# Moving the additions of squared chunks from TensorE to GpSimd ahead of two norms

## The chip, the cores and the metric

The kernel runs on one core of a Trainium2 chip. That core has five engines with queues of their own: TensorE (matrix products, PE in the rows; its weight loads are PEld), VectorE (DVE), ScalarE (ACT), GpSimd (POOL) and SyncE (SP, here only a DMA queue). The metric is the device time of one launch in microseconds; a smaller number is better. The time before is 1886.0 us, the median of three runs (1885.96 to 1886.27).

## The reference, cut to what matters

Three transformer blocks run one after another over 512 tokens of width 1024: one block with block-sparse attention, a convolution and a gated feed-forward part, and two more with other mixers. Before each mixer, before each feed-forward part and at the very end stands an RMS norm. The code below is the reference's, with what the change does not reach left out.

```
def rms_norm(x, g):
    y = x * rsqrt(mean(x * x, axis=-1) + 1e-6)
    return y * g

h = first_block(x)                  # ends in rms_norm(h, final_norm_g)
for layer in range(2):
    x = x + mixer[layer](rms_norm(x, attn_norm[layer]))
    x = x + conv_ffn(rms_norm(x, ffn_norm[layer]))
return rms_norm(x, final_norm)
```

Where the first block ends, two norms follow each other: its final norm and the attention norm of the next layer. The kernel treats them as a pair. The last norm, number 7 in the kernel, is the result.

## The kernel before, in words

The activations lie transposed in `xT`: eight chunks of 128 features by 512 tokens. All weights are cut into slabs of 128x2048 numbers that pass through two slots each of `raw`, `w_hi` and `w_lo`: SP loads a slab, ScalarE casts it into the high part (`split`, L810 and L934), VectorE subtracts to get the low part (L1156 and L1290), and TensorE multiplies high by high, high by low and low by high (L404 to L406). One slab of the feature-major kind is 8 chunks times 2 halves times 3 products, 48 matmuls of 128x512. The phases follow each other in every queue in the order in which the code is written; semaphores named in `SEMS` join the queues, and their counts are fixed numbers worked out from tables such as `SUMS` and `LATE`.

A norm needs the sum of the squares over all 1024 features. ScalarE squares the chunks one by one into `tmp` (L823; for the pair twice each, L881 and L882, the second time with the first norm's gain). A matmul with a matrix of ones then sums over the 128 partitions and copies the result to all of them. Eight chunks can be summed by eight such matmuls into one bank of PSUM, or be added first, by GpSimd, so that one matmul is left. The norms 1, 4, 5 and 6 take the second way (`add_squares`, `late_sum`). The pair takes a mix: GpSimd adds six chunks of each of its two sums, and TensorE takes the total and the two last chunks of each (L708, six matmuls). Norm 7 takes the first way (L450, eight matmuls, two of them after each of the output slabs 1 and 2 of `down3`, four after slab 3).

The pair stands where `down1` (the down projection of the first block) ends and `in2` (the input projection of the next layer) begins. `in2` is computed on values that are not yet divided by the root; the root is multiplied in when a result leaves PSUM. Its slab 0 has one half only. Behind the six sums ScalarE and VectorE work out both roots by turns (`roots_twice`, L888 to L897, and L1555, L1557), and only then VectorE evicts slab 0 (L1570 to L1576) and subtracts the low part of slab 2 (L1156). VectorE takes its instructions in order, so slab 2's low part stands behind the whole chain of the roots.

Norm 7 stands at the end of the program: the last slab of `down3`, the addition to `xT` (L1196), the two last squares, the sums, the root (L827, L830), eight multiplications (L1182) and the stores.

Of the kernel before, what the change touches and what calls it, by code (L numbers as in the profile page):

```python
# [32 lines left out]
DC = D // P  # L33
# [24 lines left out]
BASE, PAIR = {}, {}  # L58
# [29 lines left out]
    _l += _k  # L88


LATE = {1: 0, 4: 1, 5: 2, 6: 3}
AFREE = {1: 0, 4: 1, 6: 2}
SUMS = {0: 1, 1: 2, 2: 8, 4: 9, 5: 10, 6: 11, 7: 19}
NORM = {0: 0, 1: 1, 2: 2, 4: 3, 5: 4, 6: 5, 7: 6}
ROOT = {0: 1, 1: 2, 4: 3, 5: 4, 6: 5, 7: 6}
UPDATE = {"out1": 0, "down1": 1, "norm2": 2, "out2": 3, "down2": 4, "out3": 5, "down3": 6, "norm7": 7}
# [97 lines left out]
def build(nc, weights, vectors, x_in, positions, bias_rows, buckets, uk, uv,  # L194
# [4 lines left out]
    with ctx:  # L199
# [6 lines left out]
        a_hi = sb("a_hi", [P, DC, S], F32R)  # L206
        a_lo = sb("a_lo", [P, DC, S], F32R)
# [3 lines left out]
        tmp = sb("tmp", [P, 6, S])  # L211
# [9 lines left out]
        ones, ident, rotm = sq_f[:, 0, :], sq_f[:, 1, :], sq_f[:, 2, :]  # L221
# [33 lines left out]
        ps = ctx.enter_context(nc.psum_tensor("ps", [P, 8, 512], F32))  # L255
        BX, BT, BO = 3, 4, 6
# [59 lines left out]
        @block.gpsimd  # L316
        def _(pool):
            def wait(name, value):
                pool.wait_ge(sem[name], value)

            pool.dma_start(ring1[:, 0:2, :].rearrange("p a b -> p (a b)")[:, 0:520], ramp
                           ).then_inc(sem["pos_in"], 16)
            pool.dma_start(ring1[:, 2, :].bitcast(I32), positions.to_broadcast([P, S])).then_inc(sem["pos_in"], 16)
            pool.dma_start(bb[:, :], bias_rows).then_inc(sem["bias_in"], 16)
            pool.dma_start(oh[:, :], buckets).then_inc(sem["bias_in"], 16)


            pool.wait_ge(sem["brow_ev"], 2)
            pool.dma_start(rows_dram, brow[:, :]).then_inc(sem["rows_out"], 16)
            pool.wait_ge(sem["rows_out"], 16)  # L330
            for h in range(HEADS):
                mirrored = bass.AP(tensor=rows_dram.tensor, offset=h * 640, ap=[[1, P], [1, S]])
                pool.dma_start(bias_t[:, h, :], mirrored).then_inc(sem["bias_out"], 16)

            def add_squares(k):

                for c in range(1, DC):
                    wait("sq", DC * NORM[k] + c + 1)
                    if c > 1:
                        wait("acc", 7 * LATE[k] + c - 1)  # L340
                    nc.gpsimd.tensor_tensor(tmp[:, 3, :], tmp[:, 0, :] if c == 1 else tmp[:, 3, :],  # L341
                                            tmp[:, c % 2, :], ALU.add).then_inc(sem["acc"], 1)

            add_squares(1)
            for c in range(1, 6):
                for squares_in, first, total, name in (("sq", 0, 3, "acc2"), ("sq3", 2, 5, "acc3")):
                    wait(squares_in, c + 1 + (DC * NORM[2] if name == "acc2" else 0))
                    if c > 1:
                        wait(name, c - 1)
                    step = 2 if name == "acc3" else 1  # L350
                    nc.gpsimd.tensor_tensor(tmp[:, total, :], tmp[:, first if c == 1 else total, :],
                                            tmp[:, first + step * (c % 2), :], ALU.add).then_inc(sem[name], 1)
            wait("fg_dve", 4)
            pool.dma_start(decay_dram, fg[:, 2, :]).then_inc(sem["fg_out"], 16)
            wait("fg_out", 16)
            for h in range(HEADS):
                row = bass.AP(tensor=decay_dram.tensor, offset=h * S, ap=[[0, P], [1, S]])
                pool.dma_start(ncb[:, h, :], row).then_inc(sem["nc_in"], 16)
            wait("nc_in", 16 * HEADS)
            wait("cq_ev", 1)  # L360
            for u in runs_of(2)[1]:
                if u.m >= 2:
                    wait("taken", 2 * (u.n - 2) + 2)
                a = 2 + (2 * u.m) % 4
                for lane in range(2):
                    h = 2 * u.p + lane
                    nc.gpsimd.tensor_scalar(tmp[:, a + lane, 0:u.w], ncb[:, h, 0:u.w],
                                            cq_t[:, u.qt, h:h + 1], None, ALU.add).then_inc(sem["age"], 1)
                wait("age", 2 * u.m + 2)
                own = tmp[:, a:a + 2, u.w - P:u.w]  # L370
                nc.gpsimd.tensor_tensor(own, own, tri_b.unsqueeze(1).to_broadcast([P, 2, P]), ALU.add
                                        ).then_inc(sem["dec"], 1)

            add_squares(4)
            add_squares(5)
            wait("slab", BASE["in3"])
            pool.dma_start(wuk[:, :, :], uk).then_inc(sem["l3_in"], 16)
            pool.dma_start(wuv[:, :], uv).then_inc(sem["l3_in"], 16)
            wait("qkv", QKV["in3"] + 9)
            pool.dma_start(v3[1:P, :, :], v_plain[0:P - 1, :, :]).then_inc(sem["v_shift"], 16)  # L380
            pool.dma_start(v3[0:1, 1:QT, :], v_plain[P - 1:P, 0:QT - 1, :]).then_inc(sem["v_shift"], 16)
            add_squares(6)

        @block.tensor
        def _(pe):
            def wait(name, value):
                pe.wait_ge(sem[name], value)

            def slab_waits(n, o):

                wait("wlo", n + 1)
                if o >= 2:
                    wait(*BANK_FREE[o - 2])
# [31 lines left out]
            def project(name, j, fill=None, halves=(0, 1), tokens=False):  # L425
                n, o = BASE[name] + j, PAIR[name] + j
                slab_waits(n, o)
                bank = 2 * (o % 2)
                if tokens:
                    last = token_major(n % 2, bank)  # L430
                else:
                    last = feature_major(n % 2, bank, a_hi, a_lo, 0, DC, True, True, fill, halves)
                last.then_inc(sem["slab"], 1)
# [13 lines left out]

            def norm_sum(k, c):
                wait("sq", DC * NORM[k] + c + 1)
                pe.matmul(ps[:, BT, :], ones, tmp[:, c % 2, :], start=c == 0,  # L450
                          stop=c == DC - 1).then_inc(sem["sums"], 1)

            def out_half(name, j, k0, fill=lambda k: None):
# [44 lines left out]
            def ffn_down(name, f, k):  # L498
                for p in range(4):
                    k0 = 0  # L500
                    for t, nk in enumerate(DOWN_K):
                        n = BASE[name] + 3 * p + t
                        o = PAIR[name] + p
                        wait("wlo", n + 1)
                        if t == 0:
                            wait(*BANK_FREE[o - 2])
                        fill = (lambda c: wait("hlo", FC * f + c + 1)) if p == 0 else None
                        feature_major(n % 2, 2 * (o % 2), h_hi, h_lo, k0, nk, t == 0, t == 2,
                                      fill).then_inc(sem["slab"], 1)
                        k0 += nk  # L510
                    if p and k == 7:
                        norm_sum(k, 2 * p - 2)
                        norm_sum(k, 2 * p - 1)
                if k == 7:
                    norm_sum(k, 6)
                    norm_sum(k, 7)

# [181 lines left out]
            pe.matmul(ps[:, 6, 0:2], sq_f[0:HD, 0, :], small[0:HD, 0:2], start=True,  # L699
                      stop=True).then_inc(sem["lam_mm"], 1)  # L700
            project("in2", 0, in_fill("norm3"), halves=(0,))
            wait("acc2", 5)
            wait("acc3", 5)
            wait("sq", DC * NORM[2] + DC)
            wait("sq3", DC)
            for bank, tiles in ((BT, (3, 0, 1)), (BT + 1, (5, 2, 4))):
                for k, part in enumerate(tiles):
                    pe.matmul(ps[:, bank, :], ones, tmp[:, part, :], start=k == 0, stop=k == 2  # L708
                              ).then_inc(sem["sums"], 1)
            for j in range(1, 6):  # L710
                project("in2", j, tokens=j >= 5)
                if j == 4:
                    wait("r23_dve", 2)
                    wait("lam_act", 1)
                    token_rows(r23)
                    wait("fg_dve", 4)
                    for t in range(QT):
                        m = pe.transpose(ps[:, 7, t * 8:t * 8 + 8], fg[:, 1, t * P:(t + 1) * P],
                                         sq_f[0:HEADS, 1, 0:HEADS])
                    m.then_inc(sem["cq_mm"], 1)  # L720
                if j >= 2:
                    for r in (2 * (j - 2), 2 * (j - 2) + 1):
                        wait("qkv", QKV["in2"] + j)
                        rotate(2, r, 8 + r)
# [1158 lines left out]
```

## Time and profile before

| | before |
|---|---|
| median of three runs | 1886.0 us (1885.96 to 1886.27) |
| profiled execution, first to last instruction (its span) | 1884.8 us |
| TensorE matmul busy | 1816.9 us (96% of the span) |
| VectorE, ScalarE, GpSimd busy | 1096.8, 744.1, 123.8 us |
| mean granted TensorE clock | 0.992 of full speed |

The profiled execution is one more execution of the same program; of its own time the page gives the span, and the runs' median is 1.2 us above it. Times in rows count from the span's start. A row of the timeline gives start, duration, engine, source line, operation and, in brackets, how long the engine was idle before it and what released it. Matmuls overlap, so the distance from one start to the next is what a matmul costs.

### The profile page before, as it was taken

To read this page: it belongs to the slowest core of one execution; us is meant where nothing else is said; L and a number is where in the kernel's file an instruction comes from. 1 tells how busy PE (TensorE), PEld (TensorE's weight loads), DVE (VectorE), ACT (ScalarE), POOL (GpSimd) and SP (SyncE) were. 2 spreads that over 40 slices of the span, in tenths; PEclk is the share of its full clock that TensorE was granted. 3 is DMA by queue.
4 is the path that set the end of the run, shared out by engine and by line. 5 is a ranking of instruction groups with operands and counts; after the bars stand their busy time and mean duration, and the time that the engine had idled before them with its cause. 6 is when DMAs were issued, how large, how long until landed. Compare 5 with 4: busy or idle time off the path is not lost.

```text
span 1884.8 us, 23384 instructions
## 1 busy us (share of the span) xinstructions
PE 1816.9 (96%) x8886; PEld 1456.1 (77%) x8886; DVE 1096.8 (58%) x1637; ACT 744.1 (39%) x1057; POOL 123.8 (7%) x116
## 2 busy tenths in 40 slices
PE   5997999999999999989999999999998999999998
PEld 4884788888887787768888888877855788888886
DVE  5999444444333666544777662357997367667322
ACT  4226533333323235444454442222256354454321
POOL 0100100000011101631000000100000100000000
PEclk9999999999999999989999999999999999999999
DMA  4420132222233311102322223322210122322321
GB/s 157 157 90 23 46 111 89 95 106 89 90 112 112 134 68 55 58 23 89 112 89 101 99 89 112 110 102 90 90 46 1 65 93 91 110 89 90 110 91 66
DMA packets 25895, 167.29 MB, mean 89 GB/s; under 512 B 3131, under 2 KB 3259, under 8 KB 6753
## 3 DMA queue, kind: packets, MB, share of 16 engines
q1 hardware_dynamic: 23328, 158.83, 24.3%
q0 software_dynamic: 1920, 6.42, 1.2%
q8 instruction: 50, 0.82, 0.2%
q10 hardware_dynamic: 576, 1.05, 0.2%
q14 instruction: 21, 0.17, 0.0%
HBM read 163.10 MB, written 2.13 MB: 88 GB/s over the span
## 4 chain that ended last, share of the span: by engine, by line
PE 90%; DVE 6%; ACT 2%; issue 1%; DMA 0%; DVEq 0%; SPq 0%; ACTq 0%
PE ps L404 26%; PE ps L405 26%; PE ps L406 26%; PE ps L574 2%; PE ps L553 2%; PE ps L603 1%; DVE ring L1397 1%; ACT ring L957 1%; PE ps L419 1%; PE ps L418 1%; PE ps L417 1%; DVE w_lo L1156 1%; PE ps L639 1%; DVE ring L1389 1%; PE ps L522 1%
## 5 line engine op out<-in xcount | busy, mean ns | idle before, releaser
L404 PE MATMUL ps<-a_hi,w_hi 128*128 128x512 f32 x1616 | 636.7, 394 | 8.2 <-DVE a_lo L1162 3.8
L405 PE MATMUL ps<-a_lo,w_hi 128*128 128x512 f32 x1616 | 629.6, 390 | 0.0
L406 PE MATMUL ps<-a_hi,w_lo 128*128 128x512 f32 x1616 | 629.6, 390 | 0.0
L404 PEld LDWEIGHTS ps<-a_hi,w_hi 128*128 128x128 f32 x1616 | 303.7, 188 | 84.1 <-issue 17.2
L405 PEld LDWEIGHTS ps<-a_lo,w_hi 128*128 128x128 f32 x1616 | 303.8, 188 | 64.3 <-issue 2.4
L406 PEld LDWEIGHTS ps<-a_hi,w_lo 128*128 128x128 f32 x1616 | 303.7, 188 | 63.8
L1156 DVE TENSOR_TENSOR w_lo<-raw,w_hi 128x2048 fp32r<-128x2048 f32 x82 | 192.1, 2343 | 228.2 <-ACT w_hi L810 228.1
L810 ACT CAST w_hi<-raw 128x2048 fp32r<-128x2048 f32 x82 | 156.1, 1903 | 331.2 <-PE ps L406 288.2
L404 PE MATMUL ps<-h_hi,w_hi 128*128 128x512 f32 x528 | 206.2, 391 | 0.0
L406 PE MATMUL ps<-h_hi,w_lo 128*128 128x512 f32 x528 | 205.4, 389 | 0.0
L405 PE MATMUL ps<-h_lo,w_hi 128*128 128x512 f32 x528 | 205.4, 389 | 0.0
L1250 DVE TENSOR_TENSOR tmp<-ps,tmp 128x512 f32<-128x512 f32 x66 | 45.6, 691 | 175.1 <-PE ps L406 158.2
L1301 DVE SCALAR_TENSOR_TENSOR tmp<-tmp,vec 128x510 f32<-128x510 f32 (+1 forms) x176 | 120.0, 744 | 0.0
L404 PEld LDWEIGHTS ps<-h_hi,w_hi 128*128 128x128 f32 x528 | 99.1, 188 | 21.1 <-issue 0.5
L405 PEld LDWEIGHTS ps<-h_lo,w_hi 128*128 128x128 f32 x528 | 99.1, 188 | 21.0 <-issue 0.5
L406 PEld LDWEIGHTS ps<-h_hi,w_lo 128*128 128x128 f32 x528 | 99.1, 188 | 20.6
L1290 DVE TENSOR_TENSOR w_lo<-raw,w_hi 128x2048 fp32r<-128x2048 f32 x44 | 100.9, 2293 | 21.7 <-ACT w_hi L934 19.8
L934 ACT CAST w_hi<-raw 128x2048 fp32r<-128x2048 f32 x44 | 84.2, 1914 | 47.1 <-PE ps L406 47.0
L957 ACT ACTIVATE ring<-ring,stat 128x128 f32<-128x128 f32 (+3 forms) x128 | 70.9, 555 | 68.8 <-DVE stat L1389 68.8
L947 ACT ACTIVATE tmp<-tmp 128x512 f32<-128x512 f32 x44 | 27.8, 632 | 157.6 <-DVE tmp L1301 157.6
L574 PE MATMUL ps<-sq_f,ring 128*128 128x128 f32 x360 | 60.7, 297 | 27.9 <-ACT pT L977 22.9
L341 POOL TENSOR_TENSOR tmp<-tmp 128x512 f32<-128x512 f32 x28 | 36.8, 1315 | 735.4 <-ACT tmp L823 733.7
(226 smaller groups left out, 1988.2 us busy)
## 6 DMA issues: line engine op xcount, KB each, us to landing
raw<-weights_dram SPq DMA_DIRECT2D x148, 1024.0 KB, 4.9
bias_t<-bias_rows_scratch POOLq DMA_DIRECT2D x8, 256.0 KB, 4.5
ncb<-decay_rows_scratch POOLq DMA_DIRECT2D x8, 256.0 KB, 5.3
out_dram<-xT SPq DMA_DIRECT2D x8, 256.0 KB, 2.0
xT<-x_in_dram ACTq DMA_DIRECT2D x4, 256.0 KB, 6.8
xT<-x_in_dram SPq DMA_DIRECT2D x4, 256.0 KB, 9.5
v<-pT POOLq DMA_DIRECT2D x1, 1016.0 KB, 6.6
vec<-vectors_dram SPq DMA_DIRECT2D x1, 282.5 KB, 3.9
```

Source lines behind the costliest of these rows:

```text
L404: pe.matmul(dst, wh, hi[:, k0 + k, :], start=start and k == 0, stop=False)
L405: pe.matmul(dst, wh, lo[:, k0 + k, :], start=False, stop=False)
L406: last = pe.matmul(dst, wl, hi[:, k0 + k, :], start=False, stop=stop and k == nk - 1)
L553: m = pe.matmul(lane_scores(u, lane), qq, kk, start=True, stop=u.kind != "sb")
L574: m = pe.transpose(ps[:, BT + lane, b * P:(b + 1) * P], e[:, b * P:(b + 1) * P], ident)
L810: A.copy(w_hi[:, n % 2, :], raw[:, n % 2, :]).then_inc(sem["whi"], 1)
L934: A.copy(w_hi[:, n % 2, :], raw[:, n % 2, :]).then_inc(sem["whi"], 1)
L957: A.activation(e, e, ACT.Exp, bias=stat[:, slot, 0:1], scale=-1.0, accum_out=stat[:, slot, 1:2]).then_inc(sem["ex"], 1)
L1156: Vv.tensor_tensor(w_lo[:, n % 2, :], raw[:, n % 2, :], w_hi[:, n % 2, :].bitcast(F32), ALU.subtract).then_inc(sem["wlo"], 1)
L1250: Vv.tensor_tensor(tmp[:, first, :], ps[:, bank + first, :], tmp[:, 5, :], ALU.mult).then_inc(sem["evg"], 1)
L1290: Vv.tensor_tensor(w_lo[:, n % 2, :], raw[:, n % 2, :], w_hi[:, n % 2, :].bitcast(F32), ALU.subtract).then_inc(sem["wlo"], 1)
L1301: step = Vv.scalar_tensor_tensor(out=to, in0=tmp[:, g, 0:S - lag], scalar=w, in1=to, op0=ALU.mult, op1=ALU.add)
```

## The change

GpSimd now adds all eight chunks of both sums of the pair (seven additions each instead of five), so two matmuls are left of six. These two no longer stand between slab 0 and slab 1 of `in2`: TensorE does the first four chunks of slab 1, then the two sums, then the other four chunks. For norm 7 GpSimd adds chunks 0 to 5 (five additions), and TensorE takes this total and chunks 6 and 7, three matmuls behind the last slab, and none between the slabs. The squares of norm 7 now wait for GpSimd's additions in place of TensorE's sums. The instructions of VectorE, ScalarE and SP and their order stay as they are.

```diff
-LATE = {1: 0, 4: 1, 5: 2, 6: 3}
+LATE = {1: 0, 4: 1, 5: 2, 6: 3, 7: 4}
-SUMS = {0: 1, 1: 2, 2: 8, 4: 9, 5: 10, 6: 11, 7: 19}
+SUMS = {0: 1, 1: 2, 2: 4, 4: 5, 5: 6, 6: 7, 7: 10}
...
-            def add_squares(k):
-                for c in range(1, DC):
+            def add_squares(k, count=DC):
+                for c in range(1, count):
...
             add_squares(1)
-            for c in range(1, 6):
+            for c in range(1, DC):
                 for squares_in, first, total, name in (("sq", 0, 3, "acc2"), ("sq3", 2, 5, "acc3")):
...
             add_squares(6)
+            add_squares(7, DC - 2)
...
-                pe.matmul(ps[:, BT, :], ones, tmp[:, c % 2, :], start=c == 0,
+                pe.matmul(ps[:, BT, :], ones, tmp[:, c % 2, :], start=False,
                           stop=c == DC - 1).then_inc(sem["sums"], 1)
...
-                    if p and k == 7:
-                        norm_sum(k, 2 * p - 2)
-                        norm_sum(k, 2 * p - 1)
                 if k == 7:
+                    wait("acc", 7 * LATE[k] + DC - 3)
+                    pe.matmul(ps[:, BT, :], ones, tmp[:, 3, :], start=True, stop=False).then_inc(sem["sums"], 1)
                     norm_sum(k, 6)
                     norm_sum(k, 7)
...
             project("in2", 0, in_fill("norm3"), halves=(0,))
-            wait("acc2", 5)
-            wait("acc3", 5)
-            wait("sq", DC * NORM[2] + DC)
-            wait("sq3", DC)
-            for bank, tiles in ((BT, (3, 0, 1)), (BT + 1, (5, 2, 4))):
-                for k, part in enumerate(tiles):
-                    pe.matmul(ps[:, bank, :], ones, tmp[:, part, :], start=k == 0, stop=k == 2
-                              ).then_inc(sem["sums"], 1)
+            n, o = BASE["in2"] + 1, PAIR["in2"] + 1
+            slab_waits(n, o)
+            feature_major(n % 2, 2 * (o % 2), a_hi, a_lo, 0, 4, True, False)
+            for bank, total, name in ((BT, 3, "acc2"), (BT + 1, 5, "acc3")):
+                wait(name, DC - 1)
+                pe.matmul(ps[:, bank, :], ones, tmp[:, total, :], start=True, stop=True
+                          ).then_inc(sem["sums"], 1)
+            feature_major(n % 2, 2 * (o % 2), a_hi, a_lo, 4, 4, False, True, at=4).then_inc(sem["slab"], 1)
             for j in range(1, 6):
-                project("in2", j, tokens=j >= 5)
+                if j > 1:
+                    project("in2", j, tokens=j >= 5)
```

Here is TensorE's queue at the start of `in2` in the kernel before, from the last product of slab 0 on. The products with `a_hi,w_hi` that wait are the first of slab 1 (it waits for `s_wlo`, the low part) and of slab 2 (it waits for `s_wlo` and for slab 0's eviction, `s_qkv`); `tmp,sq_f` are the sums.

```order
L406 MATMUL ps<-a_hi,w_lo 128x512
L708 MATMUL ps<-tmp,sq_f 128x512 [waits s_sq,s_sq3,s_acc3,s_acc2]
L708 MATMUL ps<-tmp,sq_f 128x512 x5
L404 MATMUL ps<-a_hi,w_hi 128x512 [waits s_x,s_wlo]
L405 MATMUL ps<-a_lo,w_hi 128x512
...
L404 MATMUL ps<-a_hi,w_hi 128x512 [waits s_qkv,s_wlo]
```

The same stretch of TensorE's queue in the changed kernel, whose line numbers are one higher there:

```order
L407 MATMUL ps<-a_hi,w_lo 128x512
L405 MATMUL ps<-a_hi,w_hi 128x512 [waits s_x,s_wlo]
L406 MATMUL ps<-a_lo,w_hi 128x512
...
L707 MATMUL ps<-tmp,sq_f 128x512 [waits s_acc2]
L707 MATMUL ps<-tmp,sq_f 128x512 [waits s_acc3]
L405 MATMUL ps<-a_hi,w_hi 128x512
...
L405 MATMUL ps<-a_hi,w_hi 128x512 [waits s_qkv,s_wlo]
```

Slab 1 now begins where the sums began, and the sums stand 24 matmuls later.

The end of TensorE's queue in the kernel before, in `down3`; the products `h_hi,w_hi` that wait are the first of the output slabs 2 and 3:

```order
L450 MATMUL ps<-tmp,sq_f 128x512 [waits s_sq] x2
L404 MATMUL ps<-h_hi,w_hi 128x512 [waits s_x,s_wlo]
...
L450 MATMUL ps<-tmp,sq_f 128x512 [waits s_sq] x2
L404 MATMUL ps<-h_hi,w_hi 128x512 [waits s_x,s_wlo]
...
L450 MATMUL ps<-tmp,sq_f 128x512 [waits s_sq] x4
L199 UNCONDITIONAL_BRANCH
```

And in the changed kernel, from the last product of slab 3 on:

```order
L406 MATMUL ps<-h_lo,w_hi 128x512
L407 MATMUL ps<-h_hi,w_lo 128x512
L514 MATMUL ps<-tmp,sq_f 128x512 [waits s_acc]
L451 MATMUL ps<-tmp,sq_f 128x512 [waits s_sq] x2
L199 UNCONDITIONAL_BRANCH
```

Both pairs of sums between the slabs are gone, and one matmul has taken the place of two behind the last slab.

## Rows read from the trace of the kernel before

**Rows 1.** The page's busy time of each engine, share of the span, instructions.
```profile
PE 1816.9 (96%) x8886; PEld 1456.1 (77%) x8886; DVE 1096.8 (58%) x1637; ACT 744.1 (39%) x1057; POOL 123.8 (7%) x116
```

**Rows 2.** What PE waited for: us in total, times, longest us.
```profile
PE ps L574 <- ACT pT L977: 22.9, 20, 4.1
PE ps L404 <- DVE a_lo L1162: 3.8, 1, 3.8
PE ps L404 <- DVE w_lo L1156: 0.7, 1, 0.7
```

**Rows 3.** Timeline of PE: sums, first product of slab 1, of slab 2.
```profile
604.53 5.31 PE L708 MATMUL ps<-tmp,sq_f 128*128 128x512 f32 x12
609.28 0.79 PE L404 MATMUL ps<-a_hi,w_hi 128*128 128x512 f32 x1
...
620.61 0.39 PE L404 MATMUL ps<-a_hi,w_hi 128*128 128x512 f32 x1
```

**Rows 4.** Timeline of DVE: low parts of a `down1` slab, `in2` slabs 1, 2.
```profile
574.99 2.54 DVE L1156 TENSOR_TENSOR w_lo<-raw,w_hi 128x2048 fp32r<-128x2048 f32 x1 [3.26 <-ACT w_hi L810]
...
604.90 2.29 DVE L1156 TENSOR_TENSOR w_lo<-raw,w_hi 128x2048 fp32r<-128x2048 f32 x1 [3.26 <-ACT w_hi L810]
...
616.54 2.27 DVE L1156 TENSOR_TENSOR w_lo<-raw,w_hi 128x2048 fp32r<-128x2048 f32 x1
```

**Rows 5.** Timeline of POOL in `down1`, and what line 351 took, min/median/max ns.
```profile
571.49 7.18 POOL L351 TENSOR_TENSOR tmp<-tmp 128x512 f32<-128x512 f32 x4 [22.73 <-ACT tmp L881]
...
L351 POOL TENSOR_TENSOR tmp<-tmp x10: 1287/1298/3341, 512.8 to 575.3; 128x512 f32<-128x512 f32 x10
```

**Rows 6.** Timeline of ACT: squares in `down1` (slabs 2, 3), first root.
```profile
570.79 0.62 ACT L881 ACTIVATE tmp<-xT 128x512 f32<-128x512 f32 x1
...
600.71 0.61 ACT L881 ACTIVATE tmp<-xT 128x512 f32<-128x512 f32 x1
...
609.88 0.69 ACT L888 ACTIVATE tmp<-ps,vec 128x512 f32<-128x512 f32 x1 [5.01 <-PE ps L708]
```

**Rows 7.** A low part that PE waited for: DVE's and PE's timeline.
```profile
214.31 2.29 DVE L1156 TENSOR_TENSOR w_lo<-raw,w_hi 128x2048 fp32r<-128x2048 f32 x1 [2.50 <-ACT w_hi L810]
...
216.66 0.50 PE L404 MATMUL ps<-a_hi,w_hi 128*128 128x512 f32 x1 [0.73 <-DVE w_lo L1156]
```

**Rows 8.** Slab 0's half: us, busy PE PEld DVE ACT POOL, PEclk, DMA.
```profile
598.95:604.53 5.58, 5.58 (x26) 4.61 (x25) 2.50 (x4) 5.06 (x7) 0.00 (x0) 1.00 0.05 15
```

**Rows 9.** Timeline of DVE: additions to `xT` behind the four slabs of `down3`.
```profile
1778.71 1.28 DVE L1196 TENSOR_TENSOR xT<-xT,ps 128x512 f32<-128x512 f32 x2 [3.87 <-PE ps L406]
...
1808.64 1.28 DVE L1196 TENSOR_TENSOR xT<-xT,ps 128x512 f32<-128x512 f32 x2 [3.88 <-PE ps L406]
...
1840.33 1.28 DVE L1196 TENSOR_TENSOR xT<-xT,ps 128x512 f32<-128x512 f32 x2 [3.88 <-PE ps L406]
...
1872.03 1.28 DVE L1196 TENSOR_TENSOR xT<-xT,ps 128x512 f32<-128x512 f32 x2 [14.76 <-PE ps L406]
```

**Rows 10.** Timeline of ACT: squares of norm 7 behind slab 0, slab 3.
```profile
1779.43 1.23 ACT L823 ACTIVATE tmp<-xT 128x512 f32<-128x512 f32 x2 [6.92 <-DVE xT L1196]
...
1872.94 0.63 ACT L823 ACTIVATE tmp<-xT 128x512 f32<-128x512 f32 x1 [18.00 <-PE ps L450]
1873.80 0.63 ACT L823 ACTIVATE tmp<-xT 128x512 f32<-128x512 f32 x1 [0.23 <-PE ps L450]
```

**Rows 11.** Timeline of PE: three pauses in the attention phases.
```profile
810.15 0.44 PE L603 MATMUL ps<-pT,v 128*64 128x128 f32 x4 [2.04 <-issue]
...
822.81 1.09 PE L574 MATMUL ps<-sq_f,ring 128*128 128x128 f32 x4 [2.23 <-ACT pT L977]
...
1417.09 0.66 PE L574 MATMUL ps<-sq_f,ring 128*128 128x128 f32 x2 [4.06 <-ACT pT L977]
```

**Rows 12.** Windows behind two of these pauses; columns as in rows 8.
```profile
811.90:815.20 3.30, 3.30 (x17) 1.76 (x15) 2.47 (x9) 2.20 (x8) 3.22 (x4) 0.50 0.53 223
815.30:817.00 1.70, 1.70 (x22) 1.49 (x20) 1.34 (x4) 0.47 (x2) 1.70 (x2) 1.00 0.00 0
...
1416.00:1420.00 4.00, 2.91 (x16) 2.28 (x18) 3.96 (x10) 2.50 (x10) 0.00 (x0) 0.50 0.00 0
1420.00:1422.70 2.70, 2.70 (x11) 1.62 (x10) 1.40 (x7) 1.76 (x7) 0.00 (x0) 0.50 0.00 0
```

## The prediction, made before the changed kernel ran

> **What bounds the kernel now.** I read the page's busy times first: TensorE is busy 96% of the span, twice as long as any engine but VectorE [rows 1]. Then the list of TensorE's waits: it waits at any length only in the attention phases and once at the start; for a low part of a slab it waited once, 0.7 us [rows 2]. So outside attention every matmul taken out is worth its time, as long as nothing that TensorE meets next is late. Then the timelines of the two places that the change touches. At the start of `in2` TensorE runs without a pause: slab 0's half, six sums from 604.53, slab 1, and slab 2 at 620.61 [rows 3]. But beside it two low parts come just in time. VectorE subtracts slab 1's from 604.90 to 607.19, after slab 0's half has ended, and slab 2's from 616.54 to 618.81, 1.8 us ahead of its use [rows 3, 4]. The six sums are what covers the first, and they start the chain of roots behind which the second stands. In `down3` the timeline shows no such neighbour.
>
> **The change at the end of the program.** Between the additions behind slabs 0 and 1 of `down3` lie 29.93 us for 132 matmuls, 0.2267 us each; between the next two pairs lie 31.69 and 31.70 us, with the same products and two sums [rows 9]. The sums cost 1.76 and 1.77 us; both go: -3.53 us. ScalarE's squares, which waited for these sums, then come earlier, and so do the casts and low parts behind them. The five additions on GpSimd take about 1.3 us each [rows 5], and the last two follow the squares behind the addition at 1840.33, some 27 us ahead of their use behind the one at 1872.03. The cover is the whole slab; were it gone, one addition of 1.3 us would be on the path.
>
> Behind the last slab one sum stands in place of two. The squares of chunks 6 and 7 start 0.91 and 1.77 us after the addition, each held by a sum of TensorE; behind slab 0, where nothing holds them, the first starts after 0.72 and both take 1.23 [rows 9, 10]. Unheld, the second would end 1.95 us after the addition in place of 2.40: 0.45 us earlier. The last matmul then meets the one of chunk 6 before it, 0.88 long (half of 1.76), so that not all of it counts. I take -0.3, between 0 and -0.45. This place: -3.8 us.
>
> **The change at the start of `in2`.** I follow TensorE on the clock of the trace before.
> 1. Slab 0's half ends at 604.53 and slab 1 is next. Its low part starts at 604.90. GpSimd now adds beside it. Slab 2 of `down1` shows the same place: squares from 570.79, GpSimd from 571.49, low part from 574.99 and 2.54 long; now the squares start at 600.71 and the low part at 604.90, the same offsets within 0.02 [rows 4, 5, 6]. So it ends at 604.90 + 2.54 = 607.44. Without the meeting it would be 2.29; a whole addition of 1.30 ahead of it would make it 3.59. I take the row with the same offsets.
> 2. TensorE started 0.06 after the low part that it waited for (216.66 against 214.31 + 2.29) [rows 7]: 607.50. It has paused 2.97 us, and this eats most of what the four sums save.
> 3. Four chunks of slab 1 are 24 matmuls; slab 0's half, also 24 after a short break, took 5.58 [rows 8]. The sums start at 613.08.
> 4. GpSimd's last four additions take 7.18 from 0.70 after the squares begin [rows 5, 6], and end at 608.6. TensorE finds them done; the cover is 4.5 us.
> 5. The six sums and slab 1 took 620.61 - 604.53 = 16.08, and 48 matmuls at 0.2267 are 10.88, so six sums cost 5.20, one 0.87. Two end at 614.81.
> 6. The first root started at 609.88, 0.15 after the six sums' end at 609.73 [rows 3, 6]; now 614.96, so 5.08 us later. Nothing in the chain waits for anything else, so slab 2's low part, which ended at 618.81, ends at 623.89. Behind it in VectorE's queue stand the evictions of slab 1 and slab 3's low part, which have all of slab 2's 10.9 us.
> 7. TensorE has ended slab 1 at 614.81 + 5.44 = 620.25 and pauses 3.70 us, to 623.95. Slab 2 began at 620.61: 3.34 later, and 0.14 for a start after a break (5.58 less 5.44). This place: +3.5 us.
>
> Two places together: -3.8 + 3.5 = -0.3 us. The moved sums lose what the removed ones save.
>
> **TensorE's clock.** Two new pauses, 2.97 and 3.70 us, stand between dense products. Before, three pauses of 2.04 to 4.06 us with thin work around them [rows 11] were followed by half the granted clock, 1.2 in place of 2.4 GHz: for 3.4 us behind the first, where TensorE then was busy throughout, and for 6.7 us or more behind the last, where it had more gaps [rows 12]. No row shows a pause of that length inside dense products. Dense work of 3.4 us at half the clock loses 1.7 us, of 6.8 us 3.4; the lower end is nothing. I go by the row with dense work behind it, 1.7 for a fall, and take one fall, after the longer pause, as likeliest. The Trainium skill, "TensorE: Matmul & The Clock Gate", section "Why this matters for your kernels", tells authors to leave no gaps between bursts of matmuls, or the clock goes back to half. The rows above agree for thin work; by that rule the sum would have a fall at least at the longer pause, +1.4 us, without it -0.3.
>
> The Trainium skill, "SBUF — State Buffer", section "Who interferes with whom", says that a VectorE instruction with two inputs in SBUF and a GpSimd one that reads SBUF block each other whole, whichever came first. By its worst case step 1 would end 1.05 us later. The row with the same offsets shows 0.25, and an addition of 3341 ns beside a median of 1298 [rows 5] for the other side.
>
> **Sum.** -3.8 + 3.5 + 1.7 = +1.4 us against the profiled execution's 1884.8, so a span of 1886.2. The runs' median is 1.2 above the span, and I carry the difference over: 1886.0 + 1.3 (before rounding) = 1887.3 us.
>
> **The rivals.**
> - No fall of the clock: -0.3, 1885.7 us. For it: each pause is short and the work around it dense. Against: all pauses of 2 us or more in the rows were followed by one.
> - Both pauses are followed by a short fall: +3.4 - 0.3 = +3.1, 1889.1 us. A fall in the first pause delays the sums, the roots and slab 2 alike, so it counts in full.
> - Slower than before: the falls are long ones, as behind the pause at 1417, and after both pauses: 2 x 3.4 - 0.3 = +6.5, 1892.5 us. It decides from about 8.2 us of half clock on (3.8 us over before is 0.2%, the least that a measurement of this kernel can tell from no change). Against it: dense work follows both pauses, and the half clock in rows 12 ended soon where that was so.
> - Faster: slab 2's low part is not held by the roots and slab 1's is there in time, so that the four sums of the pair, 4 x 0.87 = 3.5, are saved as well: -7.3, 1878.7 us. For it: TensorE waited for a low part only once [rows 2]. Against it: the times in rows 4, and VectorE's fixed order.
> - The additions on GpSimd come too late and the sums wait for them: the change would then move the work without freeing TensorE. It needs 4.5 us more than rows 5 show, and costs what it exceeds that by.
>
> **How the numbers follow.** One fall 0.44, none 0.24, two short ones 0.18, long ones or late additions 0.09, the faster case 0.05. One fall's own range is 1886.9 to 1888.6, from the bounds of step 1 (-0.25 and +1.05) and of the tail (-0.15 and +0.3). The 8-in-10 range reaches from no fall with both bounds on the good side (1885.7 - 0.4 = 1885.3) and as much again for carrying the span over to the runs (1884.9) up to two short falls with 0.7 over, half of step 1's and the tail's upper bounds (1889.8). Within 0.2% (1882.2 to 1889.8) lie the first two, most of the third and part of the fourth: same 0.83, slower 0.12, faster 0.05.
>
> **What would show it.** Right: two pauses of TensorE in front of slabs 1 and 2 of `in2`, near 3.0 and 3.7 us, both released by low parts; 29.9 us between all additions of `down3`; slab 2 about 3.5 us later or, with falls, more. The granted clock behind the two pauses tells the first three cases apart. Wrong: a pause at the sums, released by GpSimd; no pause in front of slab 2; or a gain in `down3` well away from 3.5 us.

## The result, and the profile after

The changed kernel takes 1888.09 us, the median of 20 runs (1886.74 to 1891.43); the kernel before, run beside it, 1886.05 (1884.14 to 1887.20). The ratio is 1.0014, with a 95% interval of 1.0008 to 1.0021: 2.0 us slower by the medians (2.6 by the ratio), within the 0.2% that I had called no change, and inside the range of 1884.9 to 1889.8. The interval leaves out 1, so the loss is small but measured. The runs of the changed kernel spread over 4.7 us, those of the kernel before over 3.1.

The profiled execution has a span of 1888.7 us, 3.9 above that of before. The 20 runs fall into two groups, 13 from 1886.7 to 1888.5 us and seven from 1890.4 to 1891.4, all seven at a mean granted clock of 0.989, and the profiled execution, whose own time was 1890.5, is one of the seven. All pieces below are of this execution; of the larger group there is no trace.

First the start of `in2`. The timeline of TensorE shows the first products of slabs 1 and 2 and the two sums, with the pauses ahead of them in brackets; below it are VectorE's low parts of both slabs, GpSimd's last four additions, and the first root on ScalarE (start, duration, engine, line, operation).

```profile
607.45 0.63 PE L405 MATMUL ps<-a_hi,w_hi 128*128 128x512 f32 x1 [2.82 <-DVE w_lo L1157]
614.65 1.88 PE L707 MATMUL ps<-tmp,sq_f 128*128 128x512 f32 x4
625.56 0.80 PE L405 MATMUL ps<-a_hi,w_hi 128*128 128x512 f32 x1 [3.53 <-DVE w_lo L1157]
```
```profile
604.85 2.54 DVE L1157 TENSOR_TENSOR w_lo<-raw,w_hi 128x2048 fp32r<-128x2048 f32 x1 [3.26 <-ACT w_hi L811]
...
623.23 2.27 DVE L1157 TENSOR_TENSOR w_lo<-raw,w_hi 128x2048 fp32r<-128x2048 f32 x1
```
```profile
601.35 7.18 POOL L351 TENSOR_TENSOR tmp<-tmp 128x512 f32<-128x512 f32 x4 [22.72 <-ACT tmp L882]
```
```profile
616.57 0.69 ACT L889 ACTIVATE tmp<-ps,vec 128x512 f32<-128x512 f32 x1 [11.75 <-PE ps L707]
```

They answer to [rows 3 to 6]. Both new pauses are there, both released by a low part, and nothing waits for GpSimd: its last addition ends at 608.53, and the sums begin at 614.65. The low part of slab 1 took 2.54 us, as in [rows 4]. The list of TensorE's waits gives the same in one line where before it had one wait of 0.7 us [rows 2]:

```profile
PE ps L405 <- DVE w_lo L1157: 7.1, 3, 3.5
```

From where the next product would have started (0.2267 us after the last start, 604.24 and 621.63) the pauses are 2.98 and 3.70 us long, as against 2.97 and 3.70 in the prediction; the brackets count from the end of the last product and so show less.

From slab 1's start to the sums 7.20 us pass, and not the 5.58 of [rows 8]. The windows (stretch, length, busy times of PE, PEld, DVE, ACT and POOL, the granted clock, DMA) say why: the clock stands at half for over 3 us behind the first pause and for over 6.5 us around the end of the second.

```profile
607.80:611.00 3.20, 3.20 (x9) 2.48 (x8) 0.00 (x0) 0.00 (x0) 0.73 (x1) 0.50 0.69 238
611.20:614.60 3.40, 3.40 (x16) 2.80 (x15) 0.00 (x0) 0.00 (x0) 0.00 (x0) 1.00 0.14 60
624.90:631.40 6.50, 5.84 (x14) 4.64 (x15) 5.94 (x6) 2.27 (x2) 0.00 (x0) 0.50 0.59 183
631.70:640.00 8.30, 8.30 (x37) 6.69 (x36) 1.77 (x3) 0.35 (x1) 4.81 (x9) 1.00 0.58 213
```

Then the end of the program: VectorE's additions behind the four slabs of `down3` and the start of its last multiplications, and ScalarE's last two squares.

```profile
1786.33 1.28 DVE L1197 TENSOR_TENSOR xT<-xT,ps 128x512 f32<-128x512 f32 x2 [3.87 <-PE ps L407]
...
1816.25 1.29 DVE L1197 TENSOR_TENSOR xT<-xT,ps 128x512 f32<-128x512 f32 x2 [3.87 <-PE ps L407]
...
1846.17 1.28 DVE L1197 TENSOR_TENSOR xT<-xT,ps 128x512 f32<-128x512 f32 x2 [3.87 <-PE ps L407]
...
1876.10 1.29 DVE L1197 TENSOR_TENSOR xT<-xT,ps 128x512 f32<-128x512 f32 x2 [14.76 <-PE ps L407]
1880.90 5.39 DVE L1183 SCALAR_TENSOR_TENSOR xT<-xT,vec,tmp 128x512 f32<-128x512 f32 x8 [3.52 <-ACT tmp L831]
```
```profile
1876.82 1.23 ACT L824 ACTIVATE tmp<-xT 128x512 f32<-128x512 f32 x2 [17.80 <-DVE xT L1197]
```

All three distances are now 29.92 or 29.93 us, where [rows 9] had two of 31.7, and the squares run unheld as behind slab 0 in [rows 10].

The 3.9 us between the two spans, piece by piece. Slab 2 of `in2` starts at 625.56 and not at 620.61 [rows 3], 4.95 later, or 5.0 with the 0.05 by which this trace is ahead at the start of `in2`: 3.4 for its late low part and 1.6 (7.20 less 5.58) for the first fall of the clock. Slab 2 itself takes 13.83 us up to the first product behind it, and 10.88 before; another 2.95 came with the second fall. Here is that product, first before, then in the changed kernel:

```profile
631.49 1.88 PE L522 MATMUL ps<-qk,sq_f 128*128 128x512 f32 x4
639.39 1.88 PE L522 MATMUL ps<-qk,sq_f 128*128 128x512 f32 x4
```

So slab 2 ends 7.90 later. The addition behind slab 0 of `down3` is 7.62 later (1786.33 against 1778.71), so 0.28 is won back on the way. Between the slabs 3.55 are won back: the last addition is 4.07 later. The tail from there to the start of the multiplications is 4.80 us; before it was 5.00, as the row below shows (with 1872.03 of [rows 9]), so 0.2 are won. 7.90 - 0.28 - 3.55 - 0.2 = 3.9.

```profile
1877.03 5.39 DVE L1182 SCALAR_TENSOR_TENSOR xT<-xT,vec,tmp 128x512 f32<-128x512 f32 x8 [3.72 <-ACT tmp L830]
```

### The profile page after: what moved, and what is told of

Its sections match the earlier page's. It is cut to its first block, busy times and chain, and to the rows that moved or that the text cites. A ratio compares the mean times of both kernels' runs of the same rounds, so it can differ in the third digit from the quotient of the medians.

```text
span 1888.7 us, 23363 instructions
## 1 busy us (share of the span) xinstructions
PE 1815.0 (96%) x8868; PEld 1457.1 (77%) x8868; DVE 1098.7 (58%) x1637; ACT 743.9 (39%) x1057; POOL 137.4 (7%) x125
## 4 chain that ended last, share of the span: by engine, by line
PE 89%; DVE 6%; ACT 3%; issue 1%; DMA 0%; DVEq 0%; SPq 0%; ACTq 0%
PE ps L405 26%; PE ps L406 25%; PE ps L407 25%; PE ps L574 2%; PE ps L553 1%; PE ps L603 1%; DVE ring L1398 1%; ACT ring L958 1%; DVE w_lo L1157 1%; PE ps L420 1%; PE ps L419 1%; PE ps L418 1%; PE ps L639 1%; DVE ring L1390 1%; PE ps L522 1%
## 5 line engine op out<-in xcount | busy, mean ns | idle before, releaser
L341 POOL TENSOR_TENSOR tmp<-tmp 128x512 f32<-128x512 f32 x33 | 43.3, 1313 | 1058.4 <-ACT tmp L824 1056.3
```

## The experiments

Two theories stood against each other at first. Mine: the end gains 3.75 us, the pair's place loses 3.4 by two late low parts, and the falls of the clock behind the two pauses come on top. The rival: the falls only go along with the pauses, and the loss lies elsewhere. Each diff is against the changed kernel. The times are medians of five or more runs; the kernel before stood at 1885.8 beside them.

**Norm 7 alone.** The pair keeps its six sums, with their waits, ahead of slab 1 as in the kernel before.

```diff
-SUMS = {0: 1, 1: 2, 2: 4, 4: 5, 5: 6, 6: 7, 7: 10}
+SUMS = {0: 1, 1: 2, 2: 8, 4: 9, 5: 10, 6: 11, 7: 14}
...
-            for c in range(1, DC):
+            for c in range(1, 6):
...
-            n, o = BASE["in2"] + 1, PAIR["in2"] + 1
-            slab_waits(n, o)
...
+            wait("acc2", 5)
+            wait("acc3", 5)
...
+            for bank, tiles in ((BT, (3, 0, 1)), (BT + 1, (5, 2, 4))):
+                for k, part in enumerate(tiles):
...
```

> Norm 7 alone is changed; the pair of norms keeps its six sums ahead of slab 1 of in2. Theory (the end gains, the pair's place loses, the clock falls come on top): 29.9 us between all additions of down3, the tail 0.2 shorter, no new pause in in2: 3.75 us less than before, 1882.3 us, ratio 0.998. Rival (the sums between the slabs were partly hidden, the change of the pair holds the gain): 1885 us or more.

It took 1882.63 us (1880.81 to 1885.31), ratio 0.9983 (0.9974 to 0.9992): 3.2 us less. Between 600 and 640 us TensorE has no wait, as before, and the additions in `down3` stand 29.92 us apart, so that all three distances together are 3.56 us shorter. The end's gain is shown; the 3.75 us expected lie inside the interval, which reaches from 1.5 to 4.9.

**The pair alone.** Norm 7 keeps its eight sums.

```diff
-LATE = {1: 0, 4: 1, 5: 2, 6: 3, 7: 4}
+LATE = {1: 0, 4: 1, 5: 2, 6: 3}
...
-SUMS = {0: 1, 1: 2, 2: 4, 4: 5, 5: 6, 6: 7, 7: 10}
+SUMS = {0: 1, 1: 2, 2: 4, 4: 5, 5: 6, 6: 7, 7: 15}
...
-            add_squares(7, DC - 2)
...
+                    if p and k == 7:
+                        norm_sum(k, 2 * p - 2)
+                        norm_sum(k, 2 * p - 1)
```

> The pair alone is changed; norm 7 keeps its eight sums. Theory: slab 2 of in2 3.4 us later plus the falls of the clock behind two pauses, 1 to 5 us: 1890.5 to 1894, middle 1891.8 us, with a spread of over 3 us between runs. Rival (the pair's place costs nothing and the end loses): 1886 us or less.

It took 1893.90 us (1890.10 to 1895.52), ratio 1.0036 (1.0022 to 1.0050): 8.1 us by the medians, 6.8 by the ratio, which its few runs leave wide. The list of TensorE's waits between 600 and 640 us has this one row, and the kernel before has none there:

```profile
PE ps L404 <- DVE w_lo L1157: 6.4, 2, 3.5
```

So the pair's place is a loss of more than the 3.4 us that the low parts are late: even the fastest of the five runs is 4.3 above the kernel before. The loss of 8.1 and the gain of 3.2 do not add up to the 2.0 of the whole change. The profiled executions of this kernel and of the changed one have falls of the same length behind both pauses, and their times, 1894.27 and 1890.52 us, are 3.75 apart, which is what the end gains. So the rest lies in the medians, of five runs here and of 20 there; that they hold long falls in different shares is likely, but not shown.

**Both pauses filled.** The waits stay; TensorE works through matmuls whose result nobody reads while it would stand.

```diff
+            for _ in range(3):
+                pe.matmul(ps[:, 7, :], ones, cosT[:, :], start=True, stop=True)
             n, o = BASE["in2"] + 1, PAIR["in2"] + 1
             slab_waits(n, o)
...
             for j in range(1, 6):
+                if j == 2:
+                    for _ in range(4):
+                        pe.matmul(ps[:, 7, :], ones, cosT[:, :], start=True, stop=True)
```

> The changed kernel with matmuls whose result nobody reads in both pauses: three of ones with cosT (2.6 us) ahead of slab 1's wait and four (3.5 us) ahead of slab 2's. The waits stay as long as they were. Theory (2.3 us of the 2.0 us loss are falls of the clock that follow the pauses): clock 1.00 from 604 to 640 us, time 1885.6 us with a spread under 1 us. Rival (the falls are only seen there and cost nothing, the late low parts are all of it): still 1888 us, or more by the matmuls added.

It took 1885.84 us (1884.45 to 1886.62), ratio 1.0000 (0.9991 to 1.0009). The windows from the first filler to 640 us stand at the full clock:

```profile
603.90:623.30 19.40, 19.16 (x67) 12.16 (x65) 7.94 (x11) 7.50 (x12) 4.09 (x2) 1.00 0.16 55
623.40:640.00 16.60, 16.60 (x69) 13.06 (x70) 11.53 (x11) 3.51 (x2) 4.81 (x9) 1.00 0.64 214
```

Useless work added, and the time falls by 2.25 us; the slowest of these 11 runs is faster than the fastest of the 20 with the pauses open (1886.74). This settles it: without the falls the two places cancel, as the sum of -0.3 had it, and what the change costs is the clock. The spread goes down too, from 4.7 us to 2.2, which is not the less than 1 that I had expected.

**One pause filled at a time.** The first kernel has only the three matmuls ahead of slab 1 (below), the second only the four ahead of slab 2.

```diff
+            for _ in range(3):
+                pe.matmul(ps[:, 7, :], ones, cosT[:, :], start=True, stop=True)
```

> The changed kernel with three unread matmuls in the first pause alone. Theory (each fall is brought by its own pause): no fall at 608, the second fall stays: 1885.8 plus 1.7 to 2.7, so 1887.5 to 1888.5 us. Rival (the second fall comes from the first pause too, as two pauses close to each other): both falls gone, 1885.8 us.

> The changed kernel with four unread matmuls in the second pause alone. Theory: the first fall stays in some runs, the second is gone: 1885.8 plus 0 to 1.7, so 1885.8 to 1887.5 us. Rival (the first pause costs nothing, the second all): 1885.8 us in all runs.

With the first pause filled it took 1886.91 us (1885.78 to 1887.89), with the second 1886.59 (1885.41 to 1888.67); the ratios are 1.0006 (0.9997 to 1.0015) and 1.0007 (0.9998 to 1.0016). Here are the windows behind the pause that was left, of the first kernel and of the second:

```profile
604.00:612.70 8.70, 8.46 (x32) 5.66 (x31) 2.55 (x1) 0.55 (x1) 4.27 (x2) 1.00 0.36 122
623.80:626.50 2.70, 2.70 (x7) 2.15 (x8) 2.14 (x2) 1.52 (x1) 0.00 (x0) 0.54 0.63 170
627.50:640.00 12.50, 12.50 (x53) 9.65 (x52) 6.40 (x8) 1.90 (x1) 4.83 (x9) 1.00 0.62 207
```
```profile
606.80:609.50 2.70, 2.70 (x7) 2.12 (x8) 0.00 (x0) 0.00 (x0) 1.00 (x1) 0.50 0.65 170
610.20:640.00 29.80, 29.70 (x116) 21.48 (x116) 15.81 (x18) 10.74 (x12) 4.83 (x9) 1.00 0.35 118
```

In these traces each pause brings its own fall, and a filled one brings none: the rival that the second fall comes from the first pause is gone. In both kernels the fall was a short one. By the medians the second fall costs 1.1 us and the first 0.8, above 1885.84. That is smaller than the intervals, and the kernel with the first pause filled came out under its expected 1887.5 to 1888.5. The rival that the first pause costs nothing wanted 1885.8 us in all runs; three of the 11 runs with the second pause filled are at 1888.1 to 1888.7.

The traces show more. On the spot the second fall costs 1.7 us (slab 2 takes 12.61 in place of 10.88) and the first 1.4 (slab 1's first half takes 6.97 in place of 5.58). But against the kernel with both pauses filled, each of these two traces wins 1.2 us back before `down3`: they are later by 1.90 and 1.20 us behind slab 2, and by 0.73 and 0.01 at the first addition of `down3`. They win most of it in an attention phase (the first is 0.9 later at 832 us), where the clock falls in the kernel before as well [rows 12]. There the second fall is long in the trace with both filled (first row) and short in the one with the first filled (last two rows):

```profile
825.00:831.70 6.70, 5.99 (x30) 4.44 (x30) 3.28 (x8) 4.54 (x12) 0.00 (x0) 0.50 0.01 4
828.90:832.10 3.20, 3.20 (x19) 2.54 (x18) 2.30 (x6) 1.93 (x4) 0.00 (x0) 0.50 0.01 3
832.30:840.00 7.70, 6.29 (x50) 5.00 (x49) 0.69 (x1) 2.94 (x4) 0.00 (x0) 1.00 0.01 2
```

So a difference of about 1 us between medians of these kernels can come from falls that the change never touched.

**Slab 2's low part ahead of the roots.** The cast and the subtraction move to the front of the chain in both queues.

```diff
+            split(BASE["in2"] + 2)
             roots_twice()
...
             for j in range(6):
-                split(BASE["in2"] + j + 2)
+                if j:
+                    split(BASE["in2"] + j + 2)
...
+            split(BASE["in2"] + 2)
             wait("r23_act", 3)
...
-                split(n + 2)
+                if j:
+                    split(n + 2)
```

> The changed kernel with slab 2's cast and low part moved ahead of the roots in ScalarE's and VectorE's queues; nothing else. Theory (the second pause is VectorE's order: the low part stands behind the roots): slab 2 waits only for slab 0's eviction, pause 0.5 us or less in place of 3.5, no second fall; slab 2 starts 0.3 us later than in the kernel before, a first fall of 0 or 1.7 us is left: 1882.5 to 1884.2 us. Rival (the sums' late place itself holds slab 2, by slab 0's eviction behind the roots, as long as the low part did): pause of 3 us or more, 1887 us or more.

It took 1883.73 us (1882.03 to 1884.32), ratio 0.9990 (0.9981 to 0.9999). The timeline of TensorE in front of slabs 1 and 2:

```profile
607.25 0.80 PE L405 MATMUL ps<-a_hi,w_hi 128*128 128x512 f32 x1 [2.82 <-DVE w_lo L1159]
...
622.20 0.47 PE L405 MATMUL ps<-a_hi,w_hi 128*128 128x512 f32 x1 [0.47 <-DVE tmp L1574]
```

The second pause is 0.47 in place of 3.53 and is now released by slab 0's eviction. The order of the roots and the low part in VectorE's queue held slab 2, as step 6 had it. The first pause and its fall are left.

**The sums after one chunk of slab 1.**

```diff
-            feature_major(n % 2, 2 * (o % 2), a_hi, a_lo, 0, 4, True, False)
+            feature_major(n % 2, 2 * (o % 2), a_hi, a_lo, 0, 1, True, False)
...
-            feature_major(n % 2, 2 * (o % 2), a_hi, a_lo, 4, 4, False, True, at=4).then_inc(sem["slab"], 1)
+            feature_major(n % 2, 2 * (o % 2), a_hi, a_lo, 1, 7, False, True, at=1).then_inc(sem["slab"], 1)
```

> The changed kernel with the two sums after one chunk of slab 1 in place of four. Theory (the second pause is as long as the roots' chain, 9.1 us from the sums to slab 2's low part, is longer than what is left of slab 1 behind the sums): slab 1 from 607.5, sums from 608.9 to 610.6, slab 2's low part at 619.7, slab 1's end at 620.1, no second pause; slab 2 0.3 us earlier than before the change, one fall of 0 or 1.7 us at the first pause: 1882 to 1883.7 us. Rival (GpSimd's last addition, at 608.6, then holds the sums, and the pause moves there): a pause of over 1 us at the sums, 1885 us or more.

It took 1882.16 us (1880.23 to 1883.00), ratio 0.9980 (0.9971 to 0.9989). Between 600 and 640 us TensorE has one wait left, the first pause:

```profile
PE ps L405 <- DVE w_lo L1157: 2.8, 1, 2.8
```

The roots' chain fits behind the sums when seven chunks of slab 1 follow them, and does not when four do. It is a second proof, without touching the roots. Nothing waits at the sums: GpSimd's additions end at 608.12 here and the sums start at 609.77, so this rival is gone.

**Both low parts early.** On top of the kernel with slab 2's low part ahead of the roots, ScalarE casts slab 1 ahead of the pair's last four squares.

```diff
                     for c in (2 * p, 2 * p + 1):
                         high(name, k, c)
+                    if k == 2 and p == 3:
+                        split(BASE[name] + 3 * p + 4)
...
-                    split(BASE[name] + 3 * p + 4)
+                    if k != 2 or p < 3:
+                        split(BASE[name] + 3 * p + 4)
```

> The kernel with slab 2's low part ahead of the roots, and besides slab 1's cast ahead of the pair's last four squares in ScalarE's queue. Theory: slab 1's low part ends at 605.0, first pause 0.6 us, no fall; GpSimd ends at about 610.5 to 611, just at the sums; slab 2 starts at 618.8, 1.8 us earlier than before the change: 1880.5 us. Rival (the later squares make GpSimd late by more than what the cast gains): the sums wait over 1.5 us, 1882.5 us or more.

It took 1879.91 us (1878.77 to 1880.52), ratio 0.9968 (0.9956 to 0.9980): 5.9 us faster than the kernel before and the fastest of all. TensorE's timeline and GpSimd's four additions:

```profile
605.23 0.50 PE L405 MATMUL ps<-a_hi,w_hi 128*128 128x512 f32 x1 [0.31 <-DVE w_lo L1162]
610.94 2.35 PE L707 MATMUL ps<-tmp,sq_f 128*128 128x512 f32 x4
619.24 0.47 PE L405 MATMUL ps<-a_hi,w_hi 128*128 128x512 f32 x1 [0.47 <-DVE tmp L1577]
```
```profile
603.46 8.65 POOL L351 TENSOR_TENSOR tmp<-tmp 128x512 f32<-128x512 f32 x4 [24.54 <-ACT tmp L885]
```

Both pauses are under half a microsecond and the clock does not fall:

```profile
604.00:640.00 36.00, 35.12 (x145) 26.45 (x144) 22.45 (x27) 11.98 (x14) 12.91 (x13) 1.00 0.42 136
```

Slab 2 starts 1.4 us earlier than in the kernel before (1.8 expected). GpSimd's additions now meet two subtractions on VectorE and end at 612.1, later than I had expected (611 at most), so the sums are held for a moment (2.35 us in place of 1.88); the rival was right in kind and not in size.

## Why the prediction came out right

**The end.** -3.53 between the slabs was -3.55 in the trace, the tail -0.2 where I took -0.3. Norm 7 alone gives -3.56 between the slabs.

**The start of `in2`, steps 1 to 4.** Slab 1 at 607.45 (predicted 607.50), its low part 2.54 long, GpSimd's end at 608.53 (608.6). That slab 2 of `down1` is the same place at the same offsets carried all three numbers, among them the 0.25 us by which a low part takes longer beside GpSimd's additions (2.54 against 2.29); the longer delay of a whole addition did not come.

**Steps 5 to 7.** The sums came 7.20 us after slab 1's start, at half the clock for part of it; from the sums on the chain ran as before, 10.85 us to the low part's end (614.65 to 625.50, predicted 613.08 to 623.89, 10.81). The second pause was as long as predicted, 3.70 us, only 1.6 us later.

**Clock.** This was the uncertain term, and the one that was mis-sized: I took one short fall, 1.7 us, behind the longer pause. The runs put the loss at 2.25 us at the median (1888.09 with the pauses as they are, 1885.84 with both filled), and at 0.9 to 5.6 from the lowest run to the highest. Two steps failed in it. The first is that one pause only would bring a fall: both did in the profiled execution, and in the traces of all six kernels that leave one or both of them open every open pause was followed by one. The second is that the half clock would end soon because dense work follows: behind the second pause TensorE was dense from 625.56 on, and the clock still stood at half until after 631.4. The two falls cost 1.6 and 2.95 us there, 4.6 together, between my rivals of two short falls (3.4) and of two long ones (6.8); with the 1885.8 of the profiled execution that has both pauses filled this makes 1890.4, and the time was 1890.5. So the one trace of the changed kernel does not show the case that I took, and it is in part luck that the median came within 0.8 us of it; what the falls were in the runs around the median is not shown.

Why the second fall was long there and short in the kernel with the first pause filled is open. The traces show one difference. The two long falls, here and with the pair alone, began 0.8 to 0.9 us ahead of the slab's first product (the clock is 1.00 up to 624.7 and 0.50 from 624.75 on, the product starts at 625.56); the six short ones began at most 0.5 ahead of it or behind it. That this decides is not shown.

**The rivals.** The faster case fell with VectorE's two low parts, just where [rows 4] had spoken against it. GpSimd's additions did not come late. The slower case needs 3.8 us over before: the seven runs at 1890.4 to 1891.4 have it, the median does not.

## What to carry to other kernels

Ask of work that is taken off a busy engine what it was covering: here the six sums hid one low part and started the chain behind which the next one stood, and the pair's saving turned into time only when both were moved as well (1879.91 us, against 1882.63 with the pair left as it was, and the slowest run of the one is faster than the fastest of the other). A pause of 2.8 to 3.7 us in this dense stream of matmuls cost its length and then 1.4 to 3 us more in clock. What was won or lost in one place is read in the trace at that place: the medians also hold falls elsewhere, worth about 1 us. Where a wait and its effect on the clock come together, filling the wait with work that nobody reads tells them apart.

## What the runs showed of the hardware that was not expected

Pauses of 2.82 and 3.53 us between dense products were each enough for the clock to fall to 1.2 GHz, for 3.2 us or more and for 6.5 us or more, in the profiled execution; the ones of 0.47 us and less in the kernel with both low parts early were not. The same pause does not always cost the same: the second one was followed by 2.95 us of loss in one trace and by 1.7 in another. With both pauses open 20 runs spread over 4.7 us, at mean granted clocks of 0.989 to 0.991; with both filled 11 runs spread over 2.2, at 0.991 to 0.992. And matmuls that nobody reads, two stretches of 2.74 and 3.60 us where TensorE would have stood, made the program 2.25 us faster.
